# The rounded weight tiles of the input projection, moved by 64 to 288 bytes in SBUF

## Chip, cores and metric

The kernel runs on 1 core of one Trainium2 chip. The metric is the device time of one execution in microseconds, the median of several runs.

## What is computed

One block of a hybrid network on 2048 tokens of width 1024: a modulated layer norm, a mixer of two branches (a state-space scan and a short convolution), a second norm, and a mixture of 32 experts. The change touches one product of it, the input projection:

```python
h = modulate(x, sh1, sc1)                       # (1, 2048, 1024), float32
u = h @ w_in                                    # w_in: (1024, 10272)
z, xbc, dt_raw, sc_b, sc_c, sc_x, gate_logits = jnp.split(u, IN_SPLITS, axis=-1)
```

Of the 10272 columns, 32 (`dt_raw`) are computed earlier, in a product of their own; the other 10240 are 80 tiles of 128 columns.

## The kernel before

All products of float32 data whose operands are split run as three TensorE products on float32r tiles: each operand is rounded to a high part, the rest is the low part, and high x high, high x low and low x high are summed in PSUM. `product` (L161) does this for 8 steps of k; one block of 512 tokens, one PSUM bank, takes 24 matmuls of 128 x 128 weights and 512 moving columns.

The modulated input lies in SBUF for the whole projection, transposed, as `h_hi` and `h_lo` (L2427, L2428), each 8 x 2048 float32r, 65536 bytes per partition. They are the moving operands: a slice of 512 columns of one k, 2048 bytes. The weights are the stationary operand. For each of the 80 tiles SyncE loads 128 columns of `w_in` for all k into `S.prj_w` (4096 bytes per partition), ScalarE rounds them into `w_hi` (L602), and VectorE subtracts to get `w_lo` (L607). There are two of each, used in turn: even tiles take `w_hi[0]` and `w_lo[0]`, odd tiles `w_hi[1]` and `w_lo[1]`. One k of such a tile is 128 columns, 512 bytes. The trace calls them `prj_w_hi` and `prj_w_lo`, and lists the moving operand first: `prj_ps_p<-h_hi,prj_w_lo` moves `h_hi` over the weights `w_lo`.

Tiles are taken from SBUF by a stack, in the order of the code: `h_hi`, `h_lo`, `S.prj_w`, then, where the projection begins (L589, L590), `w_hi0`, `w_hi1`, `w_lo0`, `w_lo1`, then the gate bias (64 bytes), and behind it the output tiles of the stage (`prj_out`, `prj_c`, `prj_cx` and others) or, in the next stage, those of the scan.

Two stages use them. `whole_tiles` (L614) computes 56 tiles, four banks each: 56 x 4 x 24 = 5376 matmuls at L166. ScalarE and VectorE turn each finished tile into `prj_out` (convolution, gating, activation) while TensorE is at the next, and GpSimd stores it. `scan_tiles` (L840) computes the last 24 tiles between the small products of the state-space scan: `bank_step` (L983) issues 18 of them at a time, 36 for each of 64 units of the scan, 2304 in all, at L996.

Three other products of the kernel have the same form of matmul, float32r, 512 moving columns, and bear on the steps below. `branches` (L1226) moves `brn_hi`, `brn_lo` over `brn_w_hi`, `brn_w_lo`, and `experts` (L1909) moves `moe_w_hi`, `moe_w_lo` over `moe_hT` and `moe_aT`; there all tiles in between have sizes that are multiples of 512 bytes. `mix_out` (L1482) moves `mix_wo_hi`, `mix_wo_lo` (32768 bytes each, L1485) over `mix_m_hi`, `mix_m_lo` (4096 bytes each); between them lie the router weights (1024 bytes), the router bias (128 bytes) and five tiles of 4096 bytes. `steps_of` (L221) is the product for `dt_raw`: it moves `h_hi`, `h_lo` over `mod_dt_hi`, `mod_dt_lo`, which have 32 columns, 128 bytes, for each k, and start a multiple of 512 bytes behind `h_hi`.

The order within a stage is the order in which each engine's instructions are written; semaphores hold TensorE at a tile until its weights are split (`w_split`) and its PSUM is drained (`drained`).

Of the kernel before, what the change touches and what calls it, by code (L numbers as in the profile page):

```python
# [24 lines left out]
F32R = mybir.dt.float32r  # L25
# [6 lines left out]
P = 128  # L32
D = 1024
SEQ = 2048
KD = D // P
# [53 lines left out]
def wait(eng, sem, value):  # L89

    if isinstance(value, int) and value <= 0:
        return
    eng.wait_ge(sem, value)


def apart(eng, S):


    eng.sem_inc(S.passed, 1)  # L99
# [51 lines left out]
def stack(ctx, nc, phase):  # L151

    def sb(name, shape, dt=F32):
        return ctx.enter_context(nc.sbuf_tensor(f"{phase}_{name}", shape, dt))

    def ps(name, shape, dt=F32):
        return ctx.enter_context(nc.psum_tensor(f"{phase}_ps_{name}", shape, dt))
    return sb, ps
# [423 lines left out]
def project(nc, A, S, sem, sems, h_hi, h_lo):  # L582


    with ExitStack() as ctx:
        sb, _ = stack(ctx, nc, "prj")
        TB = SEQ // BANK
        w, w_in = S.prj_w, S.prj_in
        w_hi = [sb(f"w_hi{i}", [P, KD, P], F32R) for i in range(2)]  # L589
        w_lo = [sb(f"w_lo{i}", [P, KD, P], F32R) for i in range(2)]  # L590
        gb = sb("gate_b", [P, N_GATE])
        params, w_rounded, w_split, done = sem("prj_params"), sem("prj_w_rounded"), sem("prj_w_split"), sem("prj_done")

        def load_w(sp, n):
            wait(sp, w_split, n)
            apart(sp, S)
            sp.dma_start(w[:], A["w_in_t"][bass.ds(n * P, P), :].rearrange("p (k m) -> p k m", k=KD)).then_inc(w_in, 16)

        def round_w(act, n, s):
            act.wait_ge(w_in, 16 * n + 16)  # L600
            wait(act, done, n - 1)
            act.copy(w_hi[s][:], w[:]).then_inc(w_rounded, 1)  # L602

        def split_w(dve, n, s):
            dve.wait_ge(w_rounded, n + 1)
            wait(dve, done, n - 1)
            dve.tensor_tensor(w_lo[s][:], w[:], w_hi[s][:].bitcast(F32), ALU.subtract).then_inc(w_split, 1)  # L607

        whole_tiles(nc, A, S, sem, sems, h_hi, h_lo, w_hi, w_lo, gb, params, w_split, done, load_w, round_w, split_w)
        scan_tiles(nc, A, S, sem, sems, h_hi, h_lo, w_hi, w_lo, gb, w_split, done, load_w, round_w, split_w)  # L610
# [1766 lines left out]
def build(nc, A, out):  # L2377

    with ExitStack() as top:
# [37 lines left out]
        with ExitStack() as ctx:  # L2417
            sb, _ = stack(ctx, nc, "table")
            S.modT = sb("modT", [P, 2 * KD])
            S.silu_c = sb("silu_c", [P, KD])  # L2420
            S.dt = sb("dt", [P, TT * HEADS])
            S.acum = sb("acum", [P, TT * HEADS])
            S.decay = sb("decay", [P, TT * HEADS])
            S.chunk_decay = sb("chunk_decay", [P, TT * HEADS])
            with ExitStack() as hctx:
                sb, _ = stack(hctx, nc, "h")
                h_hi = sb("hi", [P, KD, SEQ], F32R)  # L2427
                h_lo = sb("lo", [P, KD, SEQ], F32R)  # L2428
                S.prj_w, S.prj_in = sb("w_in", [P, KD, P]), sem("prj_w")
                n, parts = KD * HEADS, "p (k n) -> p k n"  # L2430
                S.dt_w = S.chunk_decay[:, 0:n].rearrange(parts, k=KD)
                S.dt_bias, S.dt_alog = S.chunk_decay[:, n:n + HEADS], S.chunk_decay[:, n + HEADS:n + 2 * HEADS]
                S.dt_in = sem("dt_in")
                with ExitStack() as dctx:
                    M = Rows(dctx, nc, sem, sems)
                    front(nc, A, S, sem, sems, M, h_hi, h_lo)
                    decay(nc, A, S, sem, sems, M, h_hi, h_lo)
                project(nc, A, S, sem, sems, h_hi, h_lo)
# [99 lines left out]
```

## Time and profile before

| | us |
|---|---|
| median of 3 runs | 6005.19 (6004.82 to 6007.2) |
| profiled execution, its own time | 6007.74 |
| its span, first to last instruction | 6006.1 |
| whole-tile stage, in the span | 150.3 to 1371.2 |
| scan stage | 1371.2 to 2195.0 |
| TensorE busy, of the span | 5786.2 |
| mean granted TensorE clock | 0.98 |

The profile is one execution. Busy time of TensorE is the union of its records; single matmuls are pipelined and recorded longer than the distance to the next start, so a mean duration is no pace. The pace of a run of matmuls is read in the timeline, from the start of one to the start of a later one, divided by their count. Names are out<-moving,weights. The columns of each view are told with its first group below.

### The profile page before, as it was taken

Reading aid. Unit: us, or ns where it says so; the run is one execution under the profiler, and the core shown is the slowest. Engines: PE = TensorE matmul, PEld = TensorE weight load, DVE = VectorE, ACT = ScalarE, POOL = GpSimd, SP = SyncE. Lnnn points to the kernel's source line nnn. Section 1 sums busy time; section 2 is a strip of 40 time slices with the busy share of each in tenths; the row PEclk is TensorE's granted clock in tenths of the full one; section 3 lists DMA queues with packets and bytes.
Section 4 is the critical chain, followed back from the end, with each engine's and each line's share of the span. In section 5 each row is a group of like instructions: output and inputs, shape, how many; then the busy total and the mean of one; then the engine's idle time right before and its main releaser. Section 6 shows DMA issues by size and latency. Waiting matters only on the chain. (4 is left out here: it accounts for less than half of the span.)

```text
span 6006.1 us, 78480 instructions
## 1 busy us (share of the span) xinstructions
PE 5786.2 (96%) x27606; PEld 4695.9 (78%) x27606; DVE 4264.3 (71%) x3413; ACT 3095.5 (52%) x2844; POOL 908.9 (15%) x697
## 2 busy tenths in 40 slices
PE   6999999999999989999969999999999999999996
PEld 2888888887777768887858888888888888888883
DVE  4333322004566665556889999999999999999996
ACT  5222100113444444442157777777777777777771
POOL 1000000003333320000001111111111111111113
PEclk7999999999999999999979999999999999999998
DMA  6311111113444455554348543316467459532355
GB/s 234 135 69 69 70 42 59 67 73 124 135 136 134 137 164 185 184 184 169 127 168 332 187 144 122 122 29 247 149 221 293 145 209 410 203 94 57 127 209 190
DMA packets 298989, 924.59 MB, mean 154 GB/s; under 512 B 25856, under 2 KB 163328, under 8 KB 260928
## 3 DMA queue, kind: packets, MB, share of 16 engines
q1 hardware_dynamic: 207696, 701.59, 31.7%
q0 software_dynamic: 40656, 169.79, 10.0%
q10 hardware_dynamic: 50496, 51.39, 2.5%
q8 instruction: 81, 1.33, 0.1%
q14 instruction: 60, 0.49, 0.0%
HBM read 744.27 MB, written 178.54 MB: 154 GB/s over the span
## 5 line engine op out<-in xcount | busy, mean ns | idle before, releaser
L2123 DVE TENSOR_TENSOR moe_w_lo<-keep_w_gu,moe_w_hi 128x2048 fp32r<-128x2048 f32 x648 | 1440.2, 2282 | 3.0 <-ACT moe_w_hi L2069 2.9
L2069 ACT CAST moe_w_hi<-keep_w_gu 128x2048 fp32r<-128x2048 f32 x648 | 1239.0, 1913 | 377.6 <-PE moe_ps_gu L2012 191.2
L2129 DVE TENSOR_TENSOR moe_w_lo<-moe_w_dn,moe_w_hi 128x2048 fp32r<-128x2048 f32 x324 | 733.2, 2282 | 32.1 <-ACT moe_w_hi L2079 32.1
L2079 ACT CAST moe_w_hi<-moe_w_dn 128x2048 fp32r<-128x2048 f32 x324 | 620.4, 1915 | 256.0 <-PE moe_ps_gu L2012 256.0
L2012 PE MATMUL moe_ps_gu<-moe_w_hi,moe_hT_hi 128*128 128x512 f32 x2592 | 702.6, 393 | 12.3 <-DVE moe_w_lo L2123 12.3
L166 PE MATMUL prj_ps_p<-h_hi,prj_w_hi 128*128 128x512 f32 x1792 | 698.0, 390 | 7.7 <-DVE prj_w_lo L607 7.7
L166 PE MATMUL prj_ps_p<-h_lo,prj_w_hi 128*128 128x512 f32 x1792 | 697.6, 389 | 0.0
L166 PE MATMUL prj_ps_p<-h_hi,prj_w_lo 128*128 128x512 f32 x1792 | 697.6, 389 | 0.0
L2012 PE MATMUL moe_ps_gu<-moe_w_lo,moe_hT_hi 128*128 128x512 f32 x2592 | 694.3, 390 | 0.0
L2012 PE MATMUL moe_ps_gu<-moe_w_hi,moe_hT_lo 128*128 128x512 f32 x2592 | 694.0, 390 | 0.0
L2012 PEld LDWEIGHTS moe_ps_gu<-moe_w_lo,moe_hT_hi 128*128 128x128 f32 x2592 | 487.8, 188 | 101.8
L2012 PEld LDWEIGHTS moe_ps_gu<-moe_w_hi,moe_hT_lo 128*128 128x128 f32 x2592 | 487.3, 188 | 101.2
L2012 PEld LDWEIGHTS moe_ps_gu<-moe_w_hi,moe_hT_hi 128*128 128x128 f32 x2592 | 481.6, 188 | 108.4 <-issue 12.9
L607 DVE TENSOR_TENSOR prj_w_lo<-h_w_in,prj_w_hi 128x1024 fp32r<-128x1024 f32 x80 | 97.7, 1221 | 503.2 <-ACT prj_w_hi L602 499.7
L2041 PE MATMUL moe_ps_down<-moe_w_hi,moe_aT_hi 128*128 128x512 f32 x1296 | 407.8, 396 | 2.6 <-DVE moe_aT_lo L2157 2.6
L2041 PE MATMUL moe_ps_down<-moe_w_lo,moe_aT_hi 128*128 128x512 f32 x1296 | 400.2, 390 | 0.0
L2041 PE MATMUL moe_ps_down<-moe_w_hi,moe_aT_lo 128*128 128x512 f32 x1296 | 399.8, 390 | 0.0
L166 PEld LDWEIGHTS prj_ps_p<-h_hi,prj_w_hi 128*128 128x128 f32 x1792 | 336.7, 188 | 78.3 <-DVE prj_w_lo L607 8.4
L166 PEld LDWEIGHTS prj_ps_p<-h_hi,prj_w_lo 128*128 128x128 f32 x1792 | 336.6, 188 | 70.1
L166 PEld LDWEIGHTS prj_ps_p<-h_lo,prj_w_hi 128*128 128x128 f32 x1792 | 336.8, 188 | 69.9
L761 DVE SCALAR_TENSOR_TENSOR prj_out<-prj_ps_p,prj_conv_w,prj_out 128x2047 f32<-128x2047 f32 (+2 forms) x72 | 169.1, 2348 | 246.3 <-ACT prj_out L712 239.7
L1071 ACT ACTIVATE ssd_m<-ssd_ps_acum,table_acum 128x128 f32<-128x128 f32 x512 | 139.6, 383 | 359.7 <-PE ssd_ps_s L1038 333.0
(322 smaller groups left out, 9363.3 us busy)
## 6 DMA issues: line engine op xcount, KB each, us to landing
keep_w_gu<-in_w_gu_t SPq DMA_DIRECT2D x128, 2048.0 KB, 11.7
moe_w_dn<-in_w_down_t SPq DMA_DIRECT2D x64, 2048.0 KB, 9.9
brn_w<-in_w_branch_t SPq DMA_DIRECT2D x64, 768.0 KB, 6.7
rows_scratch<-prj_out POOLq DMA_DIRECT2D x47, 1024.0 KB, 4.4
h_w_in<-in_w_in_t SPq DMA_DIRECT2D x80, 512.0 KB, 4.3
moe_b_gu<-b_gu_scratch SPq DMA_DIRECT2D x32, 1024.0 KB, 7.6
mod_w<-in_w_ada SPq DMA_DIRECT2D x24, 1024.0 KB, 7.0
rows_scratch<-ssd_out ACTq DMA_DIRECT2D x96, 256.0 KB, 2.9
```

What stands on the lines that cost most here:

```text
L166: last = pe.matmul(out, lhs[a](k), rhs[b](k), start=(k == 0 and n == 0), stop=(k == steps - 1 and n == 2))
L607: dve.tensor_tensor(w_lo[s][:], w[:], w_hi[s][:].bitcast(F32), ALU.subtract).then_inc(w_split, 1)
L761: ins = dve.scalar_tensor_tensor(out=ob[s][:, shift:], in0=psP[s][:, :SEQ - shift], scalar=cw[:, bass.ds(i * CONV + CONV - 1 - shift, 1)], ...
L1071: last = act.activation(m[s][:, h, :], psA[:, h, :], ACT.Relu, scale=-1.0, bias=S.acum[:, col:col + 1])
L2012: last = pe.matmul(psG[:, c * BANK:(c + 1) * BANK], x[:, u, :], w[u % NB][:, c * BANK:(c + 1) * BANK], start=(u == 0 and m == 0), stop=(u ...
L2041: last = pe.matmul(psD[:, c * BANK:(c + 1) * BANK], x[:, k, :], w[b][:, j * D + c * BANK:j * D + (c + 1) * BANK], start=(k == 0 and m == 0 ...
L2069: act.copy(w_hi[n % NB][:], raw(w_gu, n)).then_inc(gu_hi, 1)
L2079: act.copy(w_hi[(GU + n) % NB][:], raw(w_dn, n)).then_inc(dn_hi, 1)
L2123: dve.tensor_tensor(w_lo[n % NB][:], raw(w_gu, n), w_hi[n % NB][:].bitcast(F32), ALU.subtract).then_inc(gu_lo, 1)
L2129: dve.tensor_tensor(w_lo[b][:], raw(w_dn, n), w_hi[b][:].bitcast(F32), ALU.subtract).then_inc(dn_lo, 1)
```

## The change

The four weight tiles become slices of one SBUF tile, in the order `w_hi0`, `w_lo0`, `w_hi1`, `w_lo1`, with a shift of 16, 32, 64 and 72 elements (64, 128, 256 and 288 bytes) added to the place of each. Their shapes and everything that writes or reads them stay. The tile is 288 bytes per partition larger than the four were, and all that is taken from the stack behind it starts 288 bytes later.

```diff
-        w_hi = [sb(f"w_hi{i}", [P, KD, P], F32R) for i in range(2)]
-        w_lo = [sb(f"w_lo{i}", [P, KD, P], F32R) for i in range(2)]
+        SHIFTS = (16, 32, 64, 72)
+        rounded = sb("rounded", [P, 4 * KD * P + SHIFTS[-1]], F32R)
+
+        def rounded_weight(i):
+
+            first = i * KD * P + SHIFTS[i]
+            return rounded[:, first:first + KD * P].rearrange("p (k m) -> p k m", k=KD)
+        w_hi, w_lo = [rounded_weight(0), rounded_weight(2)], [rounded_weight(1), rounded_weight(3)]
```

## Rows read from the trace of the kernel before

**Rows 1.** The page: busy us, share, instructions of TensorE, and its granted clock (tenths).

```profile
PE 5786.2 (96%) x27606; PEld 4695.9 (78%) x27606; DVE 4264.3 (71%) x3413; ACT 3095.5 (52%) x2844; POOL 908.9 (15%) x697
...
PEclk7999999999999999999979999999999999999998
```

**Rows 2.** The page's costliest groups: busy us, mean ns, idle before and its releaser.

```profile
L166 PE MATMUL prj_ps_p<-h_hi,prj_w_hi 128*128 128x512 f32 x1792 | 698.0, 390 | 7.7 <-DVE prj_w_lo L607 7.7
```

**Rows 3.** Windows: length, busy us (count) of each engine, clock, DMA; by stage.

```profile
150.30:1371.20 1220.90, 1220.56 (x5376) 1009.91 (x5376) 308.49 (x162) 199.09 (x133) 32.81 (x62) 1.00 0.20 73
1371.20:2195.00 823.80, 801.70 (x4985) 630.90 (x4984) 486.17 (x622) 340.11 (x790) 293.64 (x184) 1.00 0.43 132
...
2790.00:2930.00 140.00, 140.00 (x722) 117.71 (x721) 124.08 (x168) 27.31 (x51) 11.19 (x21) 1.00 0.44 159
2930.00:5900.00 2970.00, 2899.30 (x13459) 2411.71 (x13457) 2875.86 (x1868) 2190.10 (x1389) 491.18 (x344) 0.99 0.51 181
```

**Rows 4.** Waits of TensorE, 150 to 1371 us: total, times, longest.

```profile
PE prj_ps_p L166 <- DVE prj_w_lo L607: 7.7, 2, 7.3
```

**Rows 5.** Timeline of TensorE, whole-tile stage: start us, duration us, instruction.

```profile
300.07 0.39 PE L166 MATMUL prj_ps_p<-h_hi,prj_w_hi 128*128 128x512 f32 x1
...
311.86 0.39 PE L166 MATMUL prj_ps_p<-h_lo,prj_w_hi 128*128 128x512 f32 x1
```

**Rows 6.** Timeline of TensorE, experts' stage; four matmuls to a row.

```profile
3100.00 1.07 PE L2012 MATMUL moe_ps_gu<-moe_w_hi,moe_hT_hi 128*128 128x512 f32 x4
...
3107.26 1.07 PE L2012 MATMUL moe_ps_gu<-moe_w_hi,moe_hT_lo 128*128 128x512 f32 x4
```

**Rows 7.** Timeline of TensorE, branches' stage.

```profile
2399.76 0.39 PE L1460 MATMUL brn_ps_b<-brn_hi,brn_w_hi 128*128 128x512 f32 x1
...
2405.88 0.39 PE L1460 MATMUL brn_ps_a<-brn_hi,brn_w_hi 128*128 128x512 f32 x1
```

**Rows 8.** Timeline of TensorE, output product of the mixer.

```profile
2801.20 0.39 PE L1617 MATMUL mix_ps_m<-mix_wo_lo,mix_m_hi 128*128 128x512 f32 x1
...
2802.36 0.40 PE L1617 MATMUL mix_ps_m<-mix_wo_hi,mix_m_hi 128*128 128x512 f32 x1
2802.60 0.40 PE L1617 MATMUL mix_ps_m<-mix_wo_lo,mix_m_hi 128*128 128x512 f32 x1
...
2806.31 0.40 PE L1617 MATMUL mix_ps_m<-mix_wo_hi,mix_m_lo 128*128 128x512 f32 x1
```

**Rows 9.** One tile's instructions, prj_ps_p: duration ns min/median/max, starts.

```profile
L166 PE MATMUL prj_ps_p<-h_lo,prj_w_hi x1792: 387/389/628, 150.9 to 1370.6; 128*128 128x512 f32 x200
```

**Rows 10.** The same for mix_ps_m.

```profile
L1617 PE MATMUL mix_ps_m<-mix_wo_hi,mix_m_hi x256: 390/395/777, 2764.9 to 2985.5; 128*128 128x512 f32 x128
...
L1617 PE MATMUL mix_ps_m<-mix_wo_lo,mix_m_hi x256: 387/393/628, 2765.5 to 2985.7; 128*128 128x512 f32 x128
```

**Rows 11.** Timeline of TensorE, dt product, 512 moving columns.

```profile
103.51 0.39 PE L227 MATMUL mod_ps_heads<-h_lo,mod_dt_hi 128*32 128x512 f32 x1
...
107.18 0.39 PE L227 MATMUL mod_ps_heads<-h_hi,mod_dt_lo 128*32 128x512 f32 x1
```

**Rows 12.** The same product with 128 moving columns.

```profile
113.31 0.22 PE L227 MATMUL mod_ps_heads<-h_hi,mod_dt_hi 128*32 128x128 f32 x1 [0.47 <-PEq L268]
...
114.69 0.22 PE L227 MATMUL mod_ps_heads<-h_hi,mod_dt_lo 128*32 128x128 f32 x1
```

**Rows 13.** Timeline of TensorE, scan stage: two groups of 18 projection matmuls.

```profile
1730.53 0.39 PE L996 MATMUL ssd_ps_p<-h_hi,prj_w_hi 128*128 128x512 f32 x1
...
1733.07 0.39 PE L996 MATMUL ssd_ps_p<-h_hi,prj_w_lo 128*128 128x512 f32 x1
...
1734.66 0.60 PE L1017 MATMUL ssd_ps_x<-keep_ident,ssd_xT 128*128 128x128 f32 x4
...
1735.67 0.39 PE L996 MATMUL ssd_ps_p<-h_lo,prj_w_hi 128*128 128x512 f32 x1
...
1739.54 0.39 PE L1008 MATMUL ssd_ps_acum<-ssd_spread,ssd_ones_r 96*128 96x512 f32 x1
```

## Prediction

> **What bounds the kernel now.** I read the views in this order: the page's busy line, its costliest groups, the windows of the two stages that use the changed tiles, the waits of TensorE there, and then the start times of single matmuls, because nothing else is left to find.
>
> TensorE is busy for 96% of the span and its clock is granted in full almost everywhere [rows 1]. The two stages that read the four weight tiles are the whole-tile stage, 150.3 to 1371.2 us, where it is busy for 1220.56 of 1220.90 us at clock 1.00, and the scan stage, where it is busy for 801.70 of 823.80 us [rows 3]. In the first, VectorE works 308 us and ScalarE 199 us, so both follow; the only wait of TensorE on another engine is 7.7 us, 7.3 of it in one piece, for the first weights and mostly before the stage's first matmul [rows 4]. So every nanosecond that one matmul takes more or less appears 5376 times in the first stage's length, and nothing covers it.
>
> "Busy" hides what matters here. A projection matmul is recorded with 390 ns [rows 2], but the records overlap; its price is the distance between starts. From 300.07 to 311.86 us, 52 matmuls start, one each 11.79 / 52 = 0.2267 us [rows 5]. The whole stage gives the same: 1220.90 us for 5376 [rows 3], or 0.2271 with its first and last microsecond. [...]
>
> **What the change does, part by part.** It adds and removes no instruction, no wait, no transfer and no byte of work. Three things move.
>
> First, 288 bytes per partition more are taken, so everything allocated behind the weight tiles (`prj_out`, `prj_c`, the scan's tiles) starts 288 bytes later. VectorE and ScalarE have two thirds of the first stage idle [rows 3], and would have to become over twice as slow to be late. I cost this at nothing; its cover is that idle time. What it costs without cover can't be priced from a row, since no row shows one of their operations at two offsets of that kind.
>
> Second, the weight pieces. Sizes and order of the tiles show how they lie now: between the start of `h_hi` and each of `w_hi`, `w_lo` lie whole multiples of 512 bytes, a piece for one k is 128 x 4 = 512 bytes, and a moving block 512 x 4 = 2048 bytes. So each weight piece starts exactly where its moving rows start, counted modulo 512 bytes: difference 0. After the change the difference is 64 (`w_hi0`), 128 (`w_lo0`), 256 (`w_hi1`) and 288 bytes (`w_lo1`); two in three matmuls of a tile use `w_hi`.
>
> Third, nothing moves in `h_hi` and `h_lo`, or in any stage behind the scan.
>
> So the question is only: does the distance between two starts depend on that difference? The kernel has other stages to ask, all with the same float32r matmul of 512 columns at full clock.
> - Difference 0, experts: 32 matmuls between 3100.00 and 3107.26 us, 226.9 ns each [rows 6]. Difference 0, branches: 27 between 2399.76 and 2405.88, 226.7 ns each [rows 7]. These stages start at another absolute place than the projection (480 instead of 256 modulo 512), and hold the same pace to 0.2 ns.
> - Difference 128, the output product at L1617. Between `mix_wo_hi`, which moves, and `mix_m_hi`, the weights, lie 32768 + 32768 + 1024 + 128 + 5 x 4096 = 87168 bytes, which is 170 x 512 + 128. There 22 matmuls take from 2801.20 to 2806.31, 5.11 / 22 = 232.3 ns each, and they are uneven: the one that starts at 2802.36 takes 0.24 [rows 8]. The durations say it for all 256 of a kind: medians of 395 and 393 instead of 389 [rows 9, 10]. Each is its distance to the next start plus about 162 ns, so one stands for the other.
> - Mixed differences, 0, 128, 256 and 384 in turn (the dt product L227, pieces of 32 columns, 128 bytes each): 16 matmuls from 103.51 to 107.18, 229.4 ns each [rows 11]. Only long moving blocks show it: with 128 columns it is 1.38 / 23 = 60.0 ns, even [rows 12].
> - Difference 0 but just after other work, in the scan: the first 11 matmuls from 1730.53 take 230.9 ns each (to 1733.07), and only after them the pace is the even one: 7 more to 1734.66, 227.1 ns each. The next group, 17 from 1735.67 to 1739.54, takes 227.6 [rows 13].
>
> I read this as follows. The even 226.7 ns is a state which the stream falls into when weights and moving rows lie at equal offsets, a few matmuls after each break; out of it the same matmul takes 229.4 to 232.3 ns. At difference 128 no even stretch appears in those 22 matmuls. If the other new differences behave like it, the projection never gets into the even state.
>
> Value taken: 230.9 ns, from [rows 13], the same instruction on the same tiles, and between the two other rows. Bounds: 229.4 ns [rows 11] and 232.3 ns [rows 8]. The bound on the other side is a gain: the shortest durations are 387 ns, 2 ns under the median [rows 9], seen in single matmuls only.
>
> The sum. Whole tiles: 5376 x (230.9 - 226.7) = 22.6 us. Scan: now (18 matmuls in 4.13 us and 17 in 3.87) 228.6 ns each; it has 2304 of them, and TensorE is its bound too, so 2304 x (230.9 - 228.6) = 5.3 us. Together 27.9 us. Profiled: 6007.7 + 27.9 = 6035.6, against a span of 6006.1 with 1.6 us around it; the median of the runs is 6005.2, so **6033 us**. With 229.4 ns: 14.5 + 1.8 = 16.3, or 6021. With 232.3: 30.1 + 8.5 = 38.6, or 6044. The likeliest case's own range is 6021 to 6044.
>
> [...]
>
> **The rivals.**
> - *No effect.* L1617 may be slow for its own surroundings, such as VectorE with 124 of 140 us busy there against 308 of 1221 [rows 3], and the scan's first matmuls for what precedes them. Against it: the experts' stage has VectorE busier still, 2876 of 2970 us [rows 3], and keeps 226.9 [rows 6]. Time: 6005, give or take 4.
> [...]
> - *Only some differences cost.* If what counts repeats every 256 bytes, the tiles with 256 and 288 keep most of the even pace, and half of the tiles pay: about 14 us, 6019. This is slower too.
>
> **How the numbers follow.** All differences cost: 0.50. Some cost: 0.10. No effect: 0.17. Faster by the small step: 0.13; by the large one: 0.10. The prediction is the likeliest, 6033. The range takes in its bounds, the half case, no effect and the small gain, and leaves the large gain out: 5980 to 6046. A measurement of this kernel can tell about 0.2%, 12 us, from no change; so slower 0.60, same 0.17, faster 0.23.
>
> **What would show it.** Right: in the windows 150.3 to the end of the whole tiles, a stage 15 to 31 us longer with the same 5376 matmuls; median durations at L166 of 391 to 395 instead of 389, uneven; the wait rows unchanged; later stages shifted, not stretched. Wrong by no effect: 389 and an even 0.2267 us. Wrong by the gain: medians of 387 or less. Wrong in the tiles behind: durations of L761 or L712 changed. If odd and even tiles differ in pace, the difference of 256 counts otherwise than 64.

## The result and the profile after

The changed kernel takes 6043.69 us (median of 3 runs, 6043.56 to 6044.63) against 6005.19: a ratio of 1.0064, 95% interval 1.005 to 1.0078, 38.5 us more. Its profiled execution spans 6042.0 us, 35.9 more than before.

The windows of the two stages, cut at the first projection matmul, the last one, and the scan's end (columns as in [rows 3]):

```profile
148.70:1400.20 1251.50, 1251.50 (x5376) 1011.06 (x5376) 308.54 (x162) 199.06 (x133) 32.78 (x62) 1.00 0.20 72
1400.20:2232.00 831.80, 809.80 (x4985) 631.04 (x4984) 486.21 (x622) 339.77 (x790) 297.90 (x184) 0.99 0.42 131
```

The same 5376 matmuls take 1251.5 us instead of 1220.9 [rows 3], at clock 1.00, with TensorE busy all the time; VectorE and ScalarE are busy as long as before (308.5 and 199.1 us). The scan grows from 823.8 to 831.8. These are 30.6 and 8.0 us, more than the span grew by: the work ahead ends 1.6 us earlier (148.7 instead of 150.3), and small differences of later stages make the rest. TensorE's waits in this stage, which answer to [rows 4], hold no new one; the 7.4 us for the first weights stand again:

```profile
PE prj_ps_p L166 <- DVE prj_rounded L613: 7.4, 1, 7.4
```

So no wait on another engine is new, and each matmul comes later after the one before it. The weight loads are recorded as long as before, with a median of 188 ns in both kernels, so the added time isn't in their records. One tile's instructions, duration min/median/max (the trace calls all four weight tiles `prj_rounded` now):

```profile
L166 PE MATMUL prj_ps_p<-h_hi,prj_rounded x3584: 389/394/795, 148.7 to 1399.8; 128*128 128x512 f32 x200
...
L166 PE MATMUL prj_ps_p<-h_lo,prj_rounded x1792: 390/397/628, 149.3 to 1399.6; 128*128 128x512 f32 x200
```

Medians of 394 and 397 ns instead of 389 [rows 9]: not even the fastest reaches the old 387. The timeline shows the new rhythm. An even tile (differences 64, 64, 128), then an odd one (256, 256, 288):

```profile
606.75 0.39 PE L166 MATMUL prj_ps_p<-h_lo,prj_rounded 128*128 128x512 f32 x1
606.97 0.63 PE L166 MATMUL prj_ps_p<-h_hi,prj_rounded 128*128 128x512 f32 x2
607.44 0.39 PE L166 MATMUL prj_ps_p<-h_lo,prj_rounded 128*128 128x512 f32 x1
...
613.68 0.39 PE L166 MATMUL prj_ps_p<-h_lo,prj_rounded 128*128 128x512 f32 x1
```
```profile
629.01 0.40 PE L166 MATMUL prj_ps_p<-h_lo,prj_rounded 128*128 128x512 f32 x1
...
636.01 0.40 PE L166 MATMUL prj_ps_p<-h_lo,prj_rounded 128*128 128x512 f32 x1
```

From one `h_lo` matmul to the eleventh are ten rounds of three, 30 matmuls. The even tile needs 6.93 us for them, 231.0 ns each; the odd one 7.00 us, 233.3 ns; before, everything had 226.7 [rows 5]. Within a round the distances repeat to 1 ns: 228, 229, 236 ns in even tiles and 228, 232, 240 in odd ones.

### The profile page after: what moved, and what is told of

It is laid out like the page before. It is cut to its first block and busy times, and to the rows that moved or that the text cites. A ratio compares the mean times of both kernels' runs of the same rounds, so it can differ in the third digit from the quotient of the medians.

```text
span 6042.0 us, 78480 instructions
## 1 busy us (share of the span) xinstructions
PE 5823.9 (96%) x27606; PEld 4695.8 (78%) x27606; DVE 4263.3 (71%) x3413; ACT 3095.1 (51%) x2844; POOL 914.0 (15%) x697
## 5 line engine op out<-in xcount | busy, mean ns | idle before, releaser
L166 PE MATMUL prj_ps_p<-h_hi,prj_rounded 128*128 128x512 f32 x3584 | 1122.8, 394 | 7.4 <-DVE prj_rounded L613 7.4
L166 PEld LDWEIGHTS prj_ps_p<-h_hi,prj_rounded 128*128 128x128 f32 x3584 | 673.9, 188 | 172.9 <-DVE prj_rounded L613 7.6
L166 PE MATMUL prj_ps_p<-h_lo,prj_rounded 128*128 128x512 f32 x1792 | 708.9, 396 | 0.0
L1002 PE MATMUL ssd_ps_p<-h_hi,prj_rounded 128*128 128x512 f32 x1536 | 512.7, 399 | 8.7 <-PE ssd_ps_p L1002 5.0
L613 DVE TENSOR_TENSOR prj_rounded<-h_w_in,prj_rounded 128x1024 fp32r<-128x1024 f32 x80 | 97.7, 1221 | 515.0 <-ACT prj_rounded L608 511.5
L166 PEld LDWEIGHTS prj_ps_p<-h_lo,prj_rounded 128*128 128x128 f32 x1792 | 337.3, 188 | 74.7
L1002 PEld LDWEIGHTS ssd_ps_p<-h_hi,prj_rounded 128*128 128x128 f32 x1536 | 290.0, 189 | 94.2 <-issue 30.2
```

What stands on the lines that cost most here:

```text
L166: last = pe.matmul(out, lhs[a](k), rhs[b](k), start=(k == 0 and n == 0), stop=(k == steps - 1 and n == 2))
L1002: ins = pe.matmul(psP[:, B % 2, :], x[n % 2][:, k, :], y[:, k, b * BANK:(b + 1) * BANK], start=i % STEPS == 0, stop=i % STEPS == STEPS - 1)
```

## The experiments

What had to be told apart: whether the distance of the two operands does it, or its change from matmul to matmul, or the place of the tiles behind, or the absolute place; whether it repeats; and whether some distance is better than 0. In all of them but `mix_pad128` the four weight tiles are slices of one tile, as in the change, with other shifts; "difference" is the byte distance of a weight piece from its moving rows modulo 512. Paces in this section are from first to last start of 96 matmuls, median over the stage's tiles of one parity, unless rows are shown; rows, with their starts to 10 ns, can differ from it by 0.3 ns. A time without a ratio is that of a single execution.

**Only the place of what lies behind.** `pad_only`:

```diff
-        SHIFTS = (16, 32, 64, 72)
+        SHIFTS = (0, 0, 0, 0)
-        rounded = sb("rounded", [P, 4 * KD * P + SHIFTS[-1]], F32R)
+        rounded = sb("rounded", [P, 4 * KD * P + 72], F32R)
```

> The four weight tiles in one tile as in the change, but with all differences at 0; the 288 bytes stand behind them, so the output tiles and those of the scan start 288 bytes later, as in the change. Theory A (the difference between weights and moving rows sets the pace): 6005 us, distance between starts at L166 an even 226.7 ns. Theory B (the later start of the tiles behind, or the one tile instead of four, does it): 6040 us or so, and an uneven distance of about 232 ns.

6005.32 us against 6003.96 for the kernel before on the same chip, ratio 0.9998 (0.9989 to 1.0008); 226.7 ns in both parities. Its durations at L166, and those of VectorE in tiles that now start 288 bytes later:

```profile
L166 PE MATMUL prj_ps_p<-h_hi,prj_rounded x3584: 388/389/794, 147.9 to 1368.8; 128*128 128x512 f32 x200
...
L766 DVE SCALAR_TENSOR_TENSOR prj_out<-prj_ps_p,prj_conv_w,prj_out x72: 2346/2348/2351, 174.5 to 680.2; 128x2047 f32<-128x2047 f32 x24, 128x2046 f32<-128x2046 f32 x24, 128x2045 f32<-128x2045 f32 x24
```

Theory B falls: the merged tile and the 288 bytes behind it cost nothing. VectorE's 2348 ns is also the median that this group had before, so the term that the prediction costed at nothing is nothing for it even without its cover.

**Everything moved together.** `all_moved_64`: shifts of 0, and

```diff
+                sb("pad", [P, 16])
                 h_hi = sb("hi", [P, KD, SEQ], F32R)
```

> A pad of 64 bytes ahead of h_hi moves the moving rows, the weights and all behind them together; the difference stays 0. Theory A: 226.7 ns, 6005 us. Theory E (the absolute place of the weights counts, 256 modulo 512 being a good one): uneven, 230 ns or more, some 6030 us.

6008.43 us, 226.7 ns in both parities. The absolute place doesn't count, at this one displacement of 64 bytes (theory E falls for it); the difference does.

**One constant difference for each parity.** `d64_d128` has shifts of 64 bytes for both weight tiles of the even tiles and 128 for both of the odd ones:

```diff
-        SHIFTS = (16, 32, 64, 72)
+        SHIFTS = (16, 16, 32, 32)
```

> One difference for all matmuls of a tile: 64 bytes in even tiles, 128 in odd ones. Theory A: 128 gives the 232.3 ns of the output product L1617 with its pattern of seven, 64 gives something near 231; about 6040 us. Theory C (not the difference itself but its change from matmul to matmul, 64, 64, 128, keeps the stream out of the even pace; a constant one lets it in): both parities at 226.7 ns, 6005 us.

6048.56 us. Both parities are uneven; a constant difference doesn't let the stream into the even pace, so theory C falls. Even tiles, then odd tiles:

```profile
609.43 0.39 PE L166 MATMUL prj_ps_p<-h_lo,prj_rounded 128*128 128x512 f32 x1
...
616.43 0.39 PE L166 MATMUL prj_ps_p<-h_lo,prj_rounded 128*128 128x512 f32 x1
```
```profile
631.79 0.40 PE L166 MATMUL prj_ps_p<-h_lo,prj_rounded 128*128 128x512 f32 x1
...
638.76 0.39 PE L166 MATMUL prj_ps_p<-h_lo,prj_rounded 128*128 128x512 f32 x1
```

7.00 / 30 = 233.3 ns at 64 and 6.97 / 30 = 232.3 ns at 128. The second is the figure of the output product [rows 8], and not only as a mean: the distances repeat every seven matmuls, 228, 230, 233, 241, 232, 231, 232 ns, to 1 ns, here as there. One number, the difference of 128, reproduces in the projection what another stage had with other tiles, other engines' work beside it and another count of moving bytes between its k.

It isn't the only rhythm at 128, though. In `pad_only` the output product lies as before, and one stretch of it alternates between 229 and 238 ns:

```profile
2778.47 0.39 PE L1622 MATMUL mix_ps_m<-mix_wo_hi,mix_m_hi 128*128 128x512 f32 x1
...
2799.23 0.39 PE L1622 MATMUL mix_ps_m<-mix_wo_hi,mix_m_lo 128*128 128x512 f32 x1
```

These are 89 distances, 20.76 / 89 = 233.3 ns each. Two more of the 28 stretches have it there, and 13 of 28 in `all_moved_64`; the others have the rhythm of seven. So the difference alone doesn't set which uneven rhythm comes; what else does is open.

`d256_d288`, shifts (64, 64, 72, 72) elements, so 256 bytes in even tiles and 288 in odd ones:

> One difference for all matmuls of a tile: 256 bytes in even tiles, 288 in odd ones. Theory A: neither gives 226.7 ns; near the 233.3 ns that the changed kernel has in its odd tiles; 6040 us or more. Theory D (what counts repeats every 256 bytes): even tiles 226.7, odd ones uneven; about 6022 us. Theory C: both 226.7, 6005 us.

6026.11 us. Even tiles, then odd tiles:

```profile
602.35 0.39 PE L166 MATMUL prj_ps_p<-h_lo,prj_rounded 128*128 128x512 f32 x1
...
609.15 0.39 PE L166 MATMUL prj_ps_p<-h_lo,prj_rounded 128*128 128x512 f32 x1
```
```profile
624.38 0.40 PE L166 MATMUL prj_ps_p<-h_lo,prj_rounded 128*128 128x512 f32 x1
...
631.38 0.40 PE L166 MATMUL prj_ps_p<-h_lo,prj_rounded 128*128 128x512 f32 x1
```

6.80 / 30 = 226.7 ns at 256 and 233.3 at 288. Theory D holds for these: a difference of 256 bytes is as good as none. In the changed kernel the tiles with 256 run at 233.3 all the same, which needed two more runs.

**One load in three.** `lo_only` keeps the high weights at 0 and 256 and moves the low ones alone, shifts (0, 8, 64, 96) elements:

> High weights stay at a difference of 0 (even tiles) and 256 (odd tiles); only the low weights, one matmul in three, are moved: by 32 bytes in even tiles, by 128 past the 256 in odd ones. If each load pays for its own difference: two of three at 226.7 and one at 233.4 or 232.4, 228.9 and 228.6 ns on average, about 6019 us. If one load in three is enough to keep the whole stream out of the even pace, as in the odd tiles of the changed kernel (256, 256, 288: 233.3): 231 to 233 ns, about 6035 us.

6039.14 us; 233.3 ns where the low weights stand at 32, 231.2 where they stand 128 past 256. A load doesn't pay for itself alone, at a third of the price: one load in three takes the whole stream out of the even pace. The distances repeat in rounds of three, as in the changed kernel (239, 228, 233 in even tiles).

`last_256` takes 32 bytes back from one tile of the changed kernel:

```diff
-        SHIFTS = (16, 32, 64, 72)
+        SHIFTS = (16, 32, 64, 64)
```

> The changed kernel with its last shift at 256 bytes instead of 288, so that both weight tiles of the odd tiles stand at a multiple of 256. If the difference modulo 256 sets the pace and one load in three is enough to break it: odd tiles back from 233.3 to 226.7 ns, even tiles (64, 64, 128) still 231.1; 2688 x 4.4 = 11.8 us over before in the whole tiles and some 3.5 in the scan, 6020 us. If the 256 of the high weights mattered as well: odd tiles stay above 229 ns, 6035 us.

6023.14 us against 6007.28 on the same chip, ratio 1.0028 (1.0016 to 1.004). Odd tiles are back at 226.7 ns, even ones stay at 231.1. So in the changed kernel the odd tiles are slow for the 32 bytes by which `w_lo1` stands past a multiple of 256, and not for the 256.

**Is there a better difference than 0?** Eight more were looked at, two a run, the first for both weight tiles of the even tiles, the second for both of the odd ones. Only the shifts, and with them the size of the tile, differ from `d64_d128`, in elements (4, 4, 8, 8), (24, 24, 40, 40), (48, 48, 60, 60) and (52, 52, 56, 56); for the third:

```diff
-        SHIFTS = (16, 32, 64, 72)
+        SHIFTS = (48, 48, 60, 60)
```

> Difference 16 bytes in even tiles, 32 in odd ones, weights high and low alike. Theory F (every difference that is no multiple of 256 keeps the stream out of the even pace): 229 to 233 ns in both, 6025 to 6045 us. [...]

> Difference 96 bytes in even tiles, 160 in odd ones. Theory F: 229 to 233 ns in both, 6025 to 6045 us. The rival that there is a difference with a pace below 226.7 ns (the equal offset costs something too): one of them below; at 224 ns the tiles of one parity take 2688 x 2.7 = 7 us less than before.

> Difference 192 bytes in even tiles (64 short of 256) and 240 in odd ones (16 short). Theory F: 229 to 233 ns in both, 6025 to 6045 us. If the sign doesn't matter, 192 has the pattern of 64 (pairs of 231 and 235 ns, 233.3 on average). The rival below 226.7 ns as in the run with 96 and 160.

> Difference 208 bytes in even tiles, 224 in odd ones: between 192 (228.9 ns, a pattern of 232, 226, 229) and 240 (226.7, even). Theory H (weights that start up to some tens of bytes short of the moving rows' offset keep the even pace, weights that start behind it lose it): 224 even at 226.7, 208 at 226.7 to 228.9; about 6006 us. The rival with a pace below 226.7 ns: 224 or so in one of them, 5998 us or less.

| difference, bytes | pace, ns | distances in a tile, ns |
|---|---|---|
| 0 (before) | 226.7 | even |
| 16 | 233.3 | 231 to 235 |
| 32 | 233.4 | 231 or 232, 235 or 236 in turn |
| 64 | 233.3 | 231, 235 or 236 in turn |
| 96 | 234.3 | repeats every 7, 230 to 238 |
| 128 | 232.4 | repeats every 7, 228 to 241 |
| 160 | 233.3 | 231, 231, 238 |
| 192 | 228.9 | 232, 226, 229 |
| 208 | 231.8 | 226 to 236, a longer cycle |
| 224 | 233.3 | 230 to 235 |
| 240 | 226.7 | even |
| 256 | 226.7 | even |
| 288 | 233.3 | 232, 235 in turn |

The runs took 6044.85 (16, 32), 6048.44 (96, 160), 6007.48 (192, 240) and 6051.36 us (208, 224). The rows of 192, then of 240:

```profile
595.65 0.39 PE L166 MATMUL prj_ps_p<-h_lo,prj_rounded 128*128 128x512 f32 x1
...
602.51 0.39 PE L166 MATMUL prj_ps_p<-h_lo,prj_rounded 128*128 128x512 f32 x1
```
```profile
617.53 0.39 PE L166 MATMUL prj_ps_p<-h_lo,prj_rounded 128*128 128x512 f32 x1
...
624.33 0.39 PE L166 MATMUL prj_ps_p<-h_lo,prj_rounded 128*128 128x512 f32 x1
```

6.86 / 30 = 228.7 ns and 6.80 / 30 = 226.7 ns. Three theories fall. A small difference doesn't count as none: 16 has 233.3 ns. Not every difference but a multiple of 256 is slow (F): 240 is even, at 226.7. And the explanation made for that one, that weights a little short of the moving rows are harmless (H), fails at 224 and 208: I expected 226.7 ns at the first and 226.7 to 228.9 at the second, and got 233.3 and 231.8. The sign matters, since 16 is slow (233.3) and 240, which is 16 short, isn't (226.7); beyond that I have no rule that gives this table. Of the rival with a pace below 226.7 ns nothing is left among these twelve: none is below.

**The stage that was uneven before.** `mix_pad128` is the kernel before with one line more, which makes the distance of the output product 341 x 256 bytes:

```diff
+        sb("pad", [P, 32])
         mt, mt_hi, mt_lo = S.m, pair("m_hi", [P, KD, P], F32R), pair("m_lo", [P, KD, P], F32R)
```

> The kernel before, with a pad of 128 bytes ahead of mix_m_hi alone: the difference of the output product becomes 87168 + 128 = 87296 bytes, 341 times 256. Theory D (what counts repeats every 256 bytes): the 768 matmuls at L1617 go from 232.3 to 226.7 ns in their runs, after a few at another pace; about 4 us less, 6001 us. If L1617 were slow for its surroundings (VectorE, transfers), nothing changes: 232.3 ns and 6005 us.

The product falls to the even pace, in every second of its groups of 24 after some ten uneven matmuls; one kind of its matmuls, and a run of 18 of them:

```profile
L1618 PE MATMUL mix_ps_m<-mix_wo_hi,mix_m_hi x256: 389/389/765, 2756.9 to 2972.8; 128*128 128x512 f32 x128
```
```profile
2792.24 0.39 PE L1618 MATMUL mix_ps_m<-mix_wo_hi,mix_m_lo 128*128 128x512 f32 x1
...
2796.32 0.39 PE L1618 MATMUL mix_ps_m<-mix_wo_hi,mix_m_lo 128*128 128x512 f32 x1
```

The median of 395 ns [rows 10] is 389, the pace (2796.32 - 2792.24) / 18 = 226.7 ns instead of 232.3, and from the first to the last start at that line the trace has 216.3 us instead of 221.1; the eleven other runs that leave this product where it was have 219.9 to 222.1. With this the rival that L1617 was slow for its surroundings falls. In the device time the 4 us can't be seen: 6003.25 against 6004.24, ratio 0.9996 (0.9987 to 1.0005).

`d240_mix240` puts the projection's four weight tiles at 240, and was meant to put the output product there too:

```diff
-        SHIFTS = (16, 32, 64, 72)
+        SHIFTS = (60, 60, 60, 60)
...
+        sb("pad", [P, 28])
         mt, mt_hi, mt_lo = S.m, pair("m_hi", [P, KD, P], F32R), pair("m_lo", [P, KD, P], F32R)
```

> [...] Expected: 226.7 ns in both stages, the scan's matmuls at 227.5 on average or so instead of 228.5 (2304 x 1.0 = 2 us), 4 us from the output product: about 5999 us. If 240 is only as good as 0: 6001 us.

6007.66 against 6005.63 us, ratio 1.0004 (0.9995 to 1.0013). By the shapes of the tiles the output product would stand at 87168 + 112 = 87280 bytes, 240 modulo 256. Its starts don't tell it from `mix_pad128`, though: the distances after a break are the same in both, 229, 233, 236, 224, 231, 236, 228 ns, and so are the median durations, 389 ns for each of the three kinds. From this I infer that the pad of 112 bytes took 128, which makes the distance 87296 bytes, 341 x 256, as there; the traces list no addresses. Then its 226.7 ns repeats that run and says nothing of 240. The shifts of the projection lie inside one tile and are exact.

The projection has 226.7 ns at 240 in all its whole tiles. In the scan half of the groups (55 of the 110 that could be read) keep a rhythm of four instead, 226, 229, 229, 229 ns, 228.3 on average, to their end, while before all 110 end in the even pace, reached after at most some ten matmuls. On average the scan's matmuls have 228.3 ns within their groups, against 228.9 before and 228.3 in `pad_only`: 240 is as good as 0 in the sum and no better, and the 227.5 expected of it was an estimate that no run shows. No version here beats the kernel before by more than can be told.

## Why the prediction was right

*The bound.* TensorE's pace sets the length of both stages: right. VectorE and ScalarE kept their busy time (308.5 and 199.1 us), no wait appeared, and the stage grew by what the matmuls grew, 30.6 us.

*That the difference of offsets sets the pace*, read from the output product [rows 8] and the dt product [rows 11]: right, and shown by `pad_only`, `all_moved_64` and `mix_pad128`, of which the last removes the effect at the row that it was read from. That at the new differences the stream never gets into the even state was right for 64, 128 and 288 (233.3, 232.4 and 233.3 ns), and wrong for 256, which has it, at 226.7, when all weights of a tile stand there (`last_256`). The prediction's sign, that odd and even tiles differ if 256 counts otherwise than 64, came true without showing it: the odd tiles were slow for the 288 of `w_lo1`.

*The size.* The term that was mis-sized is the new pace: 230.9 ns, from [rows 13], where 231.1 and 233.3 came, 232.2 on average. Whole tiles: 22.6 us were forecast; 2688 x 4.4 + 2688 x 6.6 = 29.6 us by the paces, 30.6 in the windows. Scan: 5.3 forecast; 8.0 came. The median of 397 ns at `h_lo` lies outside the 391 to 395 that the prediction gave as its sign. The scan's first matmuls were the wrong row to take: they are a passage on the way into the even pace, with one matmul of 224 ns in it, and 128 bytes, the one new difference that had a row of its own, was nearest to [rows 8]. The upper bound, 232.3 ns and 6044 us, is what happened. It wasn't a true upper bound, though: at 96 bytes the pace is 234.3. That the time came out inside the range, 2.3 us from its end at 6046, is in part luck: no row had 64, 256 or 288, and with the constant 64 and 128 of `d64_d128` it was 6048.56.

*"Only some differences cost"*, 6019 us. Its premise was right, 256 alone keeps the even pace (226.7 ns); its price was wrong, because it let each tile pay by its high weights. In the odd tiles `w_lo1` at 288 breaks the pace of all: 233.3 ns with it, 226.7 without (`last_256`).

*No effect* fell: the place of the weights alone changes the pace by up to 7.6 ns of 226.7 (234.3 at 96 bytes).

*The gain*, 23% in all, which also set the low end of the range, was my estimate, and no run shows it: the twelve differences tried have paces from 226.7 to 234.3 ns, and none is below the 226.7 of 0. Single distances of 224 ns occur, as in `mix_pad128` after a break, beside others of 231 to 236.

What stays open is the mechanism. At most differences the distances repeat to 1 ns, and at 128 the same seven stand in two stages with unlike work beside them: VectorE is busy for 24.8 of the 60 us from 600 on in `d64_d128`, and for 124 of 140 at the output product [rows 3]. From this I guess at a cause within TensorE's own work; no run shows it. Nor do the runs say why 240 is even (226.7 ns) and 224 isn't (233.3), why a third of the loads is enough (231.2 and 233.3 in `lo_only`), or why one difference can have two rhythms. It wasn't tried what happens with fewer weight columns, or with a moving block shorter than 512, at each difference.

## What to carry to other kernels

Where a stage is bound by TensorE with 512-column float32r matmuls back to back, work out for each product how many bytes, modulo 256, its weight tile starts away from its moving tile (0 and 256 had the same 226.7 ns here), all tiles between them counted, each with the bytes that it takes in the built program, which may be more than its shape has (the starts with a pad of 112 bytes were those with one of 128); a small tile in between (here a bias of 128 bytes) can put it off and cost 2.5% of the pace (232.3 ns against 226.7). Keep it at 0 for all weight tiles of the product, since one in three was enough to spoil it (233.3 and 231.2 ns in `lo_only`). And read the pace from start to start: the busy share stood at 96% in both kernels.

## What was not expected of the hardware

- The same matmul with the same data has paces from 226.7 to 234.3 ns by the offset of its weights alone; 16 bytes are enough (233.3).
- It repeats every 256 bytes as far as tried (0 and 256 both have 226.7 ns; 32 and 288, at 233.4 and 233.3, agree to 0.1), while 240 is as good as 0 in the whole tiles (226.7) and 224 as bad as 64 (both 233.3).
- The distances between starts repeat in rhythms that go with the difference: 128 bytes shows the same one of seven, 228 to 241 ns, in two different stages. A difference can have two, though: 128 also has 229 and 238 ns in turn, and 240 the even pace and 226, 229, 229, 229 ns.
- Loads with different offsets make a common pace: 64, 64, 128 gives 231.1 ns, less than 64 alone (233.3) or 128 alone (232.4).
